# Output projections: the input split in pieces during the attentions, and the first unit by token halves around the last sample transposes

**Profiler page.** One profiled execution on the slowest core, in us unless ns is written; L12 is line 12 of the kernel. 1 busy time (PEld: TensorE's weight loads), 2 busy tenths in 40 slices (PEclk: granted clock), 3 DMA queues, 4 the chain that ended last, 5 costly groups with the idle time before them and its releaser, 6 DMA issues. The chain is left out here.

```text
span 1812.7 us, 36834 instructions
## 1 busy us (share of the span) xinstructions
PE 1710.6 (94%) x14094; PEld 1588.8 (88%) x14094; DVE 1011.9 (56%) x1850; ACT 712.7 (39%) x1239; POOL 398.4 (22%) x583
## 2 busy tenths in 40 slices
PE   8999898879899999999999999799999999999997
PEld 6999677768598999999998998555688999999997
DVE  3673455561537767778225533576636777778224
ACT  4333333320446334336224311555546333346222
POOL 1453333341001222222000001343300222222000
PEclk9999999996899999999999999899999999999999
DMA  5222211100521322223222224889821322222222
GB/s 175 70 81 82 83 37 37 37 22 1 186 82 59 91 83 81 82 86 116 93 93 71 82 70 151 299 281 325 290 70 59 93 81 81 84 90 90 93 93 88
DMA packets 78382, 188.73 MB, mean 104 GB/s; under 512 B 9443, under 2 KB 25187, under 8 KB 77907
## 3 DMA queue, kind: packets, MB, share of 16 engines
q1 hardware_dynamic: 71618, 168.38, 28.6%
q0 software_dynamic: 6672, 19.10, 3.2%
HBM read 175.90 MB, written 11.55 MB: 103 GB/s over the span
## 5 line engine op out<-in xcount | busy, mean ns | idle before, releaser
L727 PE MATMUL PB<-parts,wparts 128*128 128x288 f32 x8280 | 1109.4, 294 | 8.2 <-DVE parts L719 7.6
L727 PEld LDWEIGHTS PB<-parts,wparts 128*128 128x128 f32 x8280 | 1097.3, 189 | 10.9 <-DVE wparts L694 9.7
L672 ACT ACTIVATE wparts<-ring 128x1024 fp32r<-128x1024 f32 x195 | 206.8, 1061 | 650.4 <-PE PB L727 648.9
L694 DVE TENSOR_TENSOR wparts<-ring,wparts 128x1024 fp32r<-128x1024 f32 x171 | 209.4, 1225 | 261.7 <-ACT wparts L672 253.4
L1094 POOL COPY cnew<-arena 128x2 f32 (+1 forms) x106 | 108.3, 1022 | 320.0 <-DVE arena L1016 317.2
L1029 DVE SCALAR_TENSOR_TENSOR arena<-arena,ffw 128x512 f32<-128x512 f32 x176 | 133.5, 759 | 19.9 <-DVE arena L1030 10.6
L735 PE MATMUL PB<-parts,wparts 128*128 128x288 f32 x632 | 104.1, 310 | 3.9 <-DVE parts L546 3.4
L735 PEld LDWEIGHTS PB<-parts,wparts 128*128 128x128 f32 x632 | 89.4, 188 | 12.9 <-DVE parts L546 7.3
L1013 DVE TENSOR_TENSOR arena<-PB,stats 128x288 f32<-128x288 f32 x88 | 40.2, 457 | 104.0 <-PE PB L727 102.1
L1289 PE MATMUL PB<-arena 64*64 64x64 f32 x1500 | 61.9, 235 | 17.7 <-DVE arena L1516 14.6
L1289 PEld LDWEIGHTS PB<-arena 64*64 64x64 f32 x1500 | 57.1, 148 | 22.6 <-POOL arena L1650 9.7
(11 more groups left out here) (315 smaller groups left out, 2063.5 us busy)
## 6 DMA issues: line engine op xcount, KB each, us to landing
ring<-in_w SPq DMA_DIRECT2D x198, 512.0 KB, 3.5
arena<-in_kpages SPq DMA_DIRECT2D x64, 256.0 KB, 5.8
arena<-in_vpages SPq DMA_DIRECT2D x64, 256.0 KB, 5.1
arena<-in_kpages POOLq DMA_DIRECT2D x64, 128.0 KB, 2.6
arena<-in_vpages POOLq DMA_DIRECT2D x64, 128.0 KB, 4.9
membuf<-in_w SPq DMA_DIRECT2D x8, 512.0 KB, 5.9
arena<-in_state_dn SPq DMA_DIRECT2D x6, 512.0 KB, 5.0
o_dns_s<-arena SPq DMA_DIRECT2D x6, 512.0 KB, 3.9
```

Source lines behind the costliest of these rows:

```text
L672: nc.scalar.activation(wparts[:, 0, k, :], ring[:, k, :], ACT.Copy).then_inc(hi_ready, 1)
L694: nc.vector.tensor_tensor(wparts[:, 1, k, :], ring[:, k, :], wparts[:, 0, k, :].bitcast(F32), ALU.subtract).then_inc(lo_ready, 1)
L727: last = nc.tensor.matmul(dst(b), wpart(part, k)[:, block * P:(block + 1) * P], x[:, PART[b]], start=start and n == 0, stop=stop and n == 2)
```

**Timings so far.**

| | us |
|---|---|
| time before, median of 3 runs | 1812.81 |
| lowest, highest | 1811.72, 1814.37 |
| the profiled execution, its own time | 1814.31 |
| its span in the trace | 1812.7 |
| PE busy (share of span) | 1710.6 (94%) |
| DVE busy | 1011.9 (56%) |
| ACT busy | 712.7 (39%) |
| POOL busy | 398.4 (22%) |
| mean granted TensorE clock | 0.972 |

**Reference program.**

```python
# layer 0: dn_out (6 heads x 128 = chunks 0 to 5), mem_out (4 heads x 64 = chunks 6 and 7)
dn_out, c_new, s_new = deltanet_mixer(proj[..., :A_DN_COLS], ...)
mem_out = memory_attend(proj[..., A_DN_COLS:], mem_k[l], mem_v[l])
mix = jnp.concatenate([dn_out, mem_out], axis=-1) @ w_out_a[l]
...
# layer 1: sb_out (12 heads x 64 = chunks 0 to 5), mem_out as above
sb_out = stick_breaking(q, k_all, v_all, sb_bias[j], q_pos, k_pos).reshape(bsz, t, SB_WIDTH)
mix = jnp.concatenate([sb_out, mem_out], axis=-1) @ w_out_b[j]
...
h = h + rms_norm(mix, norm_mix_post[l])
f, fc_new = conv_ffn(rms_norm(h, norm_ffn_pre[l]), ...)
h = h + rms_norm(f, norm_ffn_post[l])
```

**Change tried.** The input split of `out_a` and `out_b` is cut into nine pieces each: eight chunks, one of them after the other, without the columns that the last sample transposes still fill, and a ninth piece with those columns. The high parts go to rows that are not in use at that time (`h_out`, `h_mem`), the low parts replace `mixT`. ACT and DVE do the pieces at given places within the attentions, and the first weight unit is split there too, into a place of its own (`wfirst`). PE computes the first unit as one token half after the other: the first half in two parts, ahead of and behind the last sample transposes, the second half behind them; then the second unit, and the others as before.

```diff
 PLAIN = ("mem0", "mem1")
-XSPLIT = [("in_a", KD), ("out_a", KD), ("up0", 2 * KD), ("down0", FF), ("k", 2 * KD), ("in_b", KD), ("out_b", KD), ("up1", 2 * KD),
+XSPLIT = [("in_a", KD), ("out_a", KD + 1), ("up0", 2 * KD), ("down0", FF), ("k", 2 * KD), ("in_b", KD), ("out_b", KD + 1), ("up1", 2 * KD),
           ("down1", FF)]
...
         hi_more = nc.alloc_sbuf_tensor_at("hi_more", [P, 4, NT], F32R, offset=mq_at)
-        THIRD = 2
+        THIRD, FIRST = 2, 3
+        wfirst = nc.alloc_sbuf_tensor_at("wfirst", [P, 2, SLOT], F32R, offset=at + 4 * (NT * XN + SBC * NT))
+        h_out = nc.alloc_sbuf_tensor_at("h_out", [P, SBC, NT], F32R, offset=at + 4 * NT * XN)
+        h_mem = nc.alloc_sbuf_tensor_at("h_mem", [P, MEMC, NT], F32R, offset=at + 4 * NT * (BIG - 2))
         PLACE["v"] = PLACE["k"]
...
         def wpart(part, slot_):
-            return wthird[:, part, :] if slot_ == THIRD else wparts[:, part, slot_, :]
+            return {THIRD: wthird, FIRST: wfirst}[slot_][:, part, :] if slot_ >= THIRD else wparts[:, part, slot_, :]
         def act_hi(act, name, i, k, first=0):
...
             nc.scalar.activation(wpart(0, THIRD), ring[:, 0, :], ACT.Copy).then_inc(hi_ready, 1)
+        def act_hi_first(act, name):
+            act.wait_ge(w_full[0], (UNIT0[name] // 2 + 1) * 16)
+            nc.scalar.activation(wpart(0, FIRST), ring[:, 0, :], ACT.Copy).then_inc(hi_ready, 1)
+        def dve_lo_first(dve, name):
+            dve.wait_ge(hi_ready, SPLIT0[name] + 1)
+            nc.vector.tensor_tensor(wpart(1, FIRST), ring[:, 0, :], wpart(0, FIRST).bitcast(F32), ALU.subtract).then_inc(lo_ready, 1)
+        def out_piece(name, n):
+            late = (SBC, KD) if name == "out_a" else (0, SBC)
+            if n == KD:
+                return slice(*late), slice(SEQ, NT)
+            return slice(n, n + 1), slice(0, SEQ if late[0] <= n < late[1] else NT)
+        def h_piece(chunks, cols):
+            return h_mem[:, chunks.start - SBC:chunks.stop - SBC, cols] if chunks.start >= SBC else h_out[:, chunks, cols]
+        def act_out_hi(act, name, pieces):
+            for n in pieces:
+                chunks, cols = out_piece(name, n)
+                nc.scalar.activation(h_piece(chunks, cols), mixT[:, chunks, cols], ACT.Copy).then_inc(xhi, 1)
+        def dve_out_lo(dve, name, pieces):
+            for n in pieces:
+                chunks, cols = out_piece(name, n)
+                dve.wait_ge(xhi, X0[name] + n + 1)
+                nc.vector.tensor_tensor(PLACE[name][2][:, chunks, cols], mixT[:, chunks, cols], h_piece(chunks, cols).bitcast(F32),
+                                        ALU.subtract).then_inc(xlo, 1)
+        def pe_out_first(pe, name, b, chunks):
+            if b == 0 and chunks.start == 0:
+                pe.wait_ge(evacuated, UNIT0[name] - 1)
+                pe.wait_ge(lo_ready, SPLIT0[name] + 1)
+            for c in chunks:
+                pe.wait_ge(xlo, XLO0[name] + (KD if b and (c >= SBC) == (name == "out_a") else c) + 1)
+                last = products_half(pe, name, PB[:, 2 * b, 0:HALF], FIRST, c, c, b, c == 0, c == KD - 1)
+            if b and chunks.stop == KD:
+                last.then_inc(unit_done, 1)
         def dve_lo_third(dve, name):
...
             h = PLACE[name][1]
+            if name.startswith("out"):
+                return h_out[:, c, :] if c < SBC else h_mem[:, c - SBC, :]
             if not name.startswith("down"):
...
             lo = PLACE[name][2]
-            pe.wait_ge(xlo, XLO0[name] + c + 1)
+            pe.wait_ge(xlo, XLO0[name] + (KD if name.startswith("out") else c) + 1)
             for n, (part, x) in enumerate(((0, hi_at(name, c)), (0, lo[:, c, :]), (1, hi_at(name, c)))):
...
                 chunk(c)
-        def pe_split(pe, name, pairs=None, end=None, between=None, third=False):
+        def pe_split(pe, name, pairs=None, end=None, between=None, third=False, second=False):
             u0, s0 = UNIT0[name], SPLIT0[name]
...
                 last.then_inc(unit_done, 1)
+            if second:
+                unit(0, 1)
             if third:
...
                 turn_v(SBC // 2 - 1, 1)
+        def pe_out_rest(pe, name):
+            pe_out_first(pe, name, 1, range(KD))
+            pe_split(pe, name, 1, KD // 2 - 1, second=True)
         def pe_down(pe, name, post):
...
                 last.then_inc(m_mixed, 1)
+                if layer == 0:
+                    pe_out_first(pe, "out_a", 0, range(0, 4))
                 pe.wait_ge(m_moved, layer + 1)
                 last.then_inc(m_back, 1)
+                if layer == 0:
+                    pe_out_first(pe, "out_a", 0, range(4, KD))
             if layer:
...
                                      PB[:, 6 + t % 2, 0:2 * P].rearrange("p (f t) -> p f t", f=2), ACT.Copy).then_inc(m_out, 1)
+            if layer == 0:
+                act.wait_ge(dn_s["dve"].sem, dn_s["dve"].at("oz1"))
+                act_out_hi(act, "out_a", range(0, 5))
             exped(0)
             for t in range(NCH):
+                if layer == 0 and t == 2:
+                    act_hi_first(act, "out_a")
+                    act_out_hi(act, "out_a", range(5, 6))
                 copied(t)
...
             put(NCH - 1)
+            if layer == 0:
+                act.wait_ge(m_out, nth(layer, NCH - 1))
+                act_out_hi(act, "out_a", range(6, KD))
             act.wait_ge(m_mixed, nth(layer, NCH))
...
                 scaled(t)
+                if layer == 0:
+                    if t == 2:
+                        dve_out_lo(dve, "out_a", range(0, 4))
+                    if t == 3:
+                        dve_lo_first(dve, "out_a")
                 if t + 2 <= NCH:
...
             st["pe"].skip(pe, SETS, "t0", "t1", "t2")
+            pe.wait_ge(hd["act"].sem, hd["act"].at("o", PAIRS - 1))
+            pe_out_first(pe, "out_b", 0, range(0, 2))
             pe_set_r(pe, SETS - 1)
+            pe_out_first(pe, "out_b", 0, range(2, KD))
         def act_head_w(act, p, e):
...
                     st["act"].skip(act, p, "y0", "y1", "yn", "xe", "xl")
+                    act.wait_ge(kv_stored, 16 * 3)
+                    act_out_hi(act, "out_b", range(0, 3))
                     act_pair_o(act, p)
+                    act_hi_first(act, "out_b")
+                    act_out_hi(act, "out_b", range(3, 5))
             st["act"].skip(act, SETS, "xw")
             act_set_o(act, SETS - 1, 0)
+            act.wait_ge(hd["act"].sem, hd["act"].at("o", PAIRS - 1))
+            act_out_hi(act, "out_b", range(5, 7))
             act_set_o(act, SETS - 1, 1)
+            act_out_hi(act, "out_b", range(7, KD))
             st["act"].skip(act, SETS, "t0", "t2")
...
             pe_mem(pe, 0)
-            pe_split(pe, "out_a", end=KD // 2 - 1)
+            pe_out_rest(pe, "out_a")
             pe_out_end(pe, "out_a", "mix_post0")
...
                     pe_sb(pe)
-                    pe_split(pe, "out_b", end=KD // 2 - 1)
+                    pe_out_rest(pe, "out_b")
                     pe_out_end(pe, "out_b", "mix_post1")
...
             act_mem(act, 0)
-            act_hi(act, "out_a", 0, 0)
-            act.wait_ge(dn_s["dve"].sem, dn_s["dve"].at("oz1"))
             act.wait_ge(m_out, nth(0, NCH))
-            act_xhi(act, "out_a", lambda c: None)
+            act_out_hi(act, "out_a", range(KD, KD + 1))
             act_hi(act, "out_a", 0, 1)
...
                     act_sb(act)
-                    act_hi(act, "out_b", 0, 0)
-                    act.wait_ge(hd["act"].sem, hd["act"].at("o", PAIRS - 1))
                     act.wait_ge(st["act"].sem, st["act"].at("m", SETS))
-                    act_xhi(act, "out_b", lambda c: None)
+                    act_out_hi(act, "out_b", range(KD, KD + 1))
                     act_hi(act, "out_b", 0, 1)
-                    act.wait_ge(kv_stored, 16 * 3)
                     act_out(act, "out_b", "mix_post1", "up1")
...
             dve_mem(dve, 0)
-            dve_lo(dve, "out_a", 0, 0)
-            x_lo(dve, nc.vector, "out_a")
+            dve_out_lo(dve, "out_a", range(4, KD + 1))
             dve_lo(dve, "out_a", 0, 1)
...
                     dve_sb(dve)
-                    dve_lo(dve, "out_b", 0, 0)
-                    x_lo(dve, nc.vector, "out_b")
+                    dve_out_lo(dve, "out_b", range(0, 3))
+                    dve_lo_first(dve, "out_b")
+                    dve_out_lo(dve, "out_b", range(3, KD + 1))
                     dve_lo(dve, "out_b", 0, 1)
```

**After the run.** New time over old: 0.9936, so faster.

| | before | after |
|---|---|---|
| median of 3 runs, us | 1812.81 | 1800.37 |
| lowest, highest, us | 1811.72, 1814.37 | 1797.93, 1800.40 |
| the profiled execution, us | 1814.31 | 1797.93 |
| its span, us | 1812.7 | 1796.2 |
| mean granted TensorE clock | 0.972 | 0.975 |

The ratio after to before is 0.9936, with a 95% interval of 0.9919 to 0.9953: 12.4 us less by the medians, 8.5 to 14.7 us by the interval. Measured once more beside the last experiment, the ratio was 0.9951 (0.9934 to 0.9968).

What follows compares the result with a forecast made beforehand. TensorE was taken to bound the kernel at both output projections. Idle time plus slow first units gave 6.0 us in the first and 6.75 in the second, 12.8 together: 1812.8 - 12.8 = 1800.0 us, range 1796 to 1805.

Steps and rivals of the forecast that it cites:

- the clock's term: First units of both output projections: time above 6.40 us saved at 2.4 GHz, (8.56 - 6.40) and (9.40 - 6.40) us.
- The idle time goes.: TensorE between the first attention's last transposes and its output projection, likewise in the second: 3.86 and 3.75 us idle vanish.
- The surplus of the first unit over 6.40 us is the clock.: First units take 8.56 and 9.40 us because TensorE runs some microseconds at 1.2 GHz after the idle time.
- The inserted splits fit into the attention's own waits.: First attention's 21 us: ScalarE busy 11.97 us, VectorE 11.07, leaving room for input splits (5.43 us) and first weight split.
- The strongest way to the other side: Inserted splits delay both attentions (10.9 us), first units stay slow, only 7.6 us idle time won: 1816 us; slower overall 0.03.
- The transposes come up to one microsecond later, and filling the gap gives up to one back.: Around the last transposes: up to one microsecond later, few small pieces affected; first-unit products filling the gap may give one more.
- Some half clock may stay in the first attention, which would take two microseconds back.: First attention: some half clock may remain there, taking two microseconds of the gain back.

Runs made afterwards that it cites:

- the last experiment: Kernel before the change, with 7 products of no use on TensorE in each idle time ahead of a first unit; 1804.74 us beside 1810.36, ratio 0.9968.

**Why the prediction was right.**

The kernel with the change took 1800.37 us where 1800 us were predicted. The two causes that the forecast named, idle time and low clock, carry the gain. Two of its details were off: 0.7 us of the clock's term was not the clock's, and the low clock thought possible in the first attention was there, but as much before the change as behind it. That the time was met within 0.4 us is partly luck: the three runs lie 2.5 us apart, and a second measurement gave 10.1 us less than the kernel before in place of 12.4.

The main cause of the gain is that TensorE no longer stands idle between the last sample transposes and the first product of each output projection (3.86 and 3.75 us), and that with this idle time the low clock behind it goes as well (4.5 us). The forecast put it so, and the change's traces show 6.68 and 6.72 us less between the samples' products, the step ahead of those transposes, and the end of the first unit, the first 48 products of a projection, 13.4 us in all, against 6.0 + 6.75 = 12.8 us forecast. With the early splits kept and TensorE held idle until they were all done, the time was back at 0.9992 (0.9979 to 1.0006) of the kernel before. The same kernel without this wait took 1796.96 us where it took 1808.83, so the wait alone cost 11.9 us: early splits give next to nothing while the engine waits.

- "The idle time goes." It did. The price of the idle time was rightly read from the rows of the timeline before TensorE's first product.
- "The surplus of the first unit over 6.40 us is the clock." Mostly. Of the surplus of 5.2 us (8.56 and 9.40 against 6.40 us) the clock is 4.5: with seven useless products in each idle time and nothing else changed, the first units took 6.75 and 6.74 us at a granted clock of 1.00, and the kernel 1804.74 us beside 1810.36, a ratio of 0.9968 (0.9955 to 0.9980). The remaining 0.7 us was neither the clock's nor saved by the change, but lies in the comparison: a unit's release is the start of the weight split that waits for its end; 6.40 us runs from the release of one unit to that of the next, 8.56 and 9.40 from a unit's first product to its release. Taken in the same way, a first unit at a granted clock of 1.00 and without a wait took 6.73 us in both projections (497.01 to 503.74 and 1308.31 to 1315.04, with the whole first unit behind the transposes), as good as the 6.75 and 6.74 us with the chunks still coming one by one. So the pace of the low parts cost nothing measurable. What the term had too much, the trace makes up elsewhere: with the whole first unit behind the transposes, its first product starts some 0.25 us ahead of their end in each projection, and the products laid around them give 0.8 us more. That the sum of 12.8 us lies so near 13.4 is in this part luck. The Trainium skill, "TensorE: Matmul & The Clock Gate", section "What's actually happening", says that "the default state is throttled, and activity releases the throttle", with two levels, 1.2 and 2.4 GHz. By this rule useless products keep the throttle released; the traces agree, with a granted clock of 1.00 over those first units, where the kernel before had 0.50 during 3.4 us of the first one (501.61 to 505.00) and 5.55 us of the second (1322.35 to 1327.90).
- "The inserted splits fit into the attention's own waits." They did. The strongest way to the other side was that they would delay the attention. From its first scores to the samples' products the first attention took 24.24 us before (470.20 to 494.44), 24.96 in the changed kernel's first profile (467.33 to 492.29) and 24.19 in its second (469.57 to 493.76). The 0.7 us in between is a wait for the memory keys' DMA, which was 0.99 us before, 1.76 in the first profile and 0.98 in the second; the longest, 2.21 us, belongs to the kernel before with seven useless products, where no split was moved. Of the second attention the forecast had counted no room; it was not delayed either: from the end of the first projection's first unit to its last samples' products it was 805.18 us before and 804.35 after.
- "The transposes come up to one microsecond later, and filling the gap gives up to one back." Both held: the transposes start 3.55 us behind the start of the samples' products in place of 2.65 us in the first projection, and 3.61 in place of 2.84 us in the second. The filling gave 0.74 us in the first and only 0.05 us in the second. Over both, the kernel with the first unit wholly behind the transposes was 0.8 us worse in the trace. Its time was 1796.96 us beside 1810.66, a ratio of 0.9924 (0.9907 to 0.9941), so laying the first unit around the transposes carries next to nothing of the measured gain.
- "Some half clock may stay in the first attention, which would take two microseconds back." It stayed and took nothing back, because it is no part of the change: for about the first ten microseconds of that attention the granted clock is 0.50 before and after alike, and in the changed kernel it is 1.00 again well ahead of the first unit. What this half clock costs was not tested. The windows, before and then after:

```profile
470.20:480.80 10.60, 9.16 (x38) 6.80 (x40) 6.39 (x7) 4.97 (x18) 0.93 (x4) 0.50 1.01 321
...
467.33:477.00 9.67, 8.23 (x34) 6.03 (x36) 5.97 (x7) 6.99 (x22) 0.93 (x4) 0.50 1.00 309
```

With the second projection's part put back behind its attention, the kernel took 1803.96 us beside 1810.66, a ratio of 0.9968 (0.9955 to 0.9980). By the traces the two projections give half of the gain each, 6.68 and 6.72 us.

What stays open is the size. The traces say 13.4 us; the times say 12.4 us in one measurement and 10.1 in another, with intervals that overlap. No stretch of the traces shows a place where the difference would be given back.

**What to carry to other kernels.**

Here an idle time ahead of a chain of products cost TensorE more than its length: 3.86 and 3.75 us cost 1.8 and 2.7 us more through the clock. Price such a gap by the granted clock of the stretch behind it, and compare the first unit with a like unit taken between the same two events: measured from release to release a unit is 0.33 us shorter here than from its first product (6.40 against 6.73 us). Where the input of a large product is prepared in pieces, prepare each piece in the waits of the stage before; here that gave the whole gain within the noise (a ratio of 0.9924, against 0.9936 and 0.9951 for the change), and the finer interleaving of the products themselves was not needed.

**What was not expected of the hardware.**

The clock's fall kept no fixed distance from the idle time. In the kernel before, it fell about 1.1 us into the idle time of the first projection and at least 2.7 us into that of the second; in a kernel with the early splits, whose TensorE was made to wait 3.30 us in its first projection until all of them were done, it fell only when TensorE had worked again for 1.1 us: 1.00 from 498.20, where the products began, to 499.30, and 0.50 from 499.80 to 502.60. For nearly the same idle time the low clock cost the first units of the kernel before 1.8 and 2.7 us, and those of the kernel made to wait 1.5 and 1.4 us (8.27 and 8.12 us against 6.73), so the length of a gap did not tell its price. The windows of the kernel before:

```profile
497.75:498.80 1.05, 0.00 (x0) 0.00 (x0) 0.00 (x0) 0.98 (x5) 0.00 (x0) 1.00 0.00 0
...
499.30:505.00 5.70, 3.40 (x14) 3.43 (x15) 5.43 (x8) 5.70 (x10) 0.00 (x0) 0.50 0.30 95
...
1318.60:1321.30 2.70, 0.00 (x0) 0.00 (x0) 0.99 (x1) 2.63 (x7) 0.00 (x0) 1.00 0.00 0
...
1322.35:1327.90 5.55, 5.55 (x23) 5.55 (x24) 5.55 (x8) 3.47 (x6) 0.00 (x0) 0.50 0.33 97
```

A float32 product of 128x128 by 128x288 is issued as two matmuls and takes some 0.48 us at full clock (15 products in 7.44 us and 7 in 3.56 us, so 8 more in 3.88 us); a float32r product of the same shape takes 0.133 us (6.40 us for the 48 of a unit). The ratio is 3.6. The Trainium skill, "FP8 and Floating Point Precision", section "TensorE Precision Notes", says that true float32 takes four passes through the array; the measured ratio is near four, though no run here shows the passes.
